# Experts: landed rows are copied to TensorE's source tile by a transfer on GpSimd's queue instead of by VectorE

## What was changed

`place` moves from VectorE to GpSimd: the copy of one half of `landing` to `xg` (128 x 1024 float32, 0.5 MB) becomes a DMA from SBUF to SBUF on GpSimd's queue. GpSimd waits for the gather of that block and for the turn of the block before, and issues it behind the gather of the block after. TensorE and the next gather wait for its landing (`placed`, 16 for each transfer) where they waited for VectorE's copy (`moved`). VectorE no longer touches the rows.

```diff
@@ -1692,7 +1692,7 @@
         hid_high, hid_low = sb("hid_high", [P, KF, P]), sb("hid_low", [P, KF, P])
         ig_now, is_now = ([sb(f"{n}{q}", [P, 1], I32) for q in range(2)] for n in ("ig_now", "is_now"))
         gathered, added = ([sem(s, f"{name}_{n}{q}") for q in range(2)] for n in ("gathered", "added"))
-        rows_in, moved, y_free = (sem(s, f"{name}_{n}") for n in ("rows_in", "rows_moved", "y_free"))
+        placed, place_seen, y_free = (sem(s, f"{name}_{n}") for n in ("rows_placed", "place_seen", "y_free"))
         turned, xh_ready, xl_ready = (sem(s, f"{name}_{x}") for x in ("turned", "xh_ready", "xl_ready"))
         gu_done, silu_ready, hid_ready, hid_turned = (sem(s, f"{name}_{x}") for x in ("gu_done", "silu_ready", "hid_ready", "hid_turned"))
         hh_ready, hl_ready, down_done, y_ready = (sem(s, f"{name}_{x}") for x in ("hh_ready", "hl_ready", "down_done", "y_ready"))
@@ -1740,10 +1740,13 @@
                     pool.indirect_dma_start(landing[:, q * D:(q + 1) * D], None, mo.rows, bass.IndirectOffsetOnAxis(ap=ig_now[q][:, 0:1], axis=0),
                                             bounds_check=T - 1, oob_is_err=False).then_inc(gathered[q], 16)
 
-                def landed(q, n):
+                def place(q, n, turns):
 
                     pool.wait_ge(gathered[q], 16 * n)
-                    pool.sem_inc(rows_in, 1)
+                    if turns is not None:
+                        pool.wait_ge(turned, turns)
+                    pool.sem_inc(place_seen, 1)
+                    pool.dma_start(xg[:, :], landing[:, q * D:(q + 1) * D]).then_inc(placed, 16)
 
                 def free_y(q, n):
 
@@ -1769,22 +1772,23 @@
                 pool.wait_ge(y_zero, 1)
                 for i in range(2):
                     pool.dma_start(mo.spare[64 * i:64 * i + 64, :], y_blk[0:64, i * D:(i + 1) * D]).then_inc(added[i], 16)
-                landed(0, 1)
-                landed(1, 1)
+                place(0, 1, None)
                 free_y(0, 1)
-                pool.wait_ge(moved, 1)
+                pool.wait_ge(placed, 16)
                 gather(2, 0)
+                place(1, 1, 2)
                 end = first_block(pool, E)
                 pairs = end >> 1
                 with pool.Fori(0, pairs) as j:
                     for q in range(2):
                         g = 2 * j + q
                         scatter(g, q, g + 1, j + 1 + q)
-                        pool.wait_ge(moved, g + 2)
+                        pool.wait_ge(placed, 16 * (g + 2))
                         gather(g + 3, 1 - q)
-                        landed(q, j + 2)
+                        place(q, j + 2, 2 * (g + 2))
                         free_y(1 - q, j + 1 + q)
-                landed(0, pairs + 2)
+                pool.wait_ge(gathered[0], 16 * (pairs + 2))
+                pool.wait_ge(placed, 32 * (pairs + 1))
                 scatter(2 * pairs, 0, 2 * pairs + 1, pairs + 1)
                 free_y(1, pairs + 1)
                 scatter(2 * pairs + 1, 1, 2 * pairs + 2, pairs + 2)
@@ -1831,7 +1835,7 @@
                         pe.matmul(to, x_hi, R(of_k(w_lo, k)), start=False, stop=False)
                         last = pe.matmul(to, x_lo, R(of_k(w_hi, k)), start=False, stop=(k == KD - 1))
                     last.then_inc(gu_done, 1)
-                    pe.wait_ge(moved, g + 2)
+                    pe.wait_ge(placed, 16 * (g + 2))
                     turn()
                     down(g, r)
                     pe.wait_ge(hid_ready, g + 1)
@@ -1850,7 +1854,7 @@
                     return hi
 
                 pe.reg_mov(slot_before, 0)
-                pe.wait_ge(moved, 1)
+                pe.wait_ge(placed, 16)
                 turn()
                 experts(pe, expert)
                 down(first_block(pe, E), (E - 1) % RAW)
@@ -1924,12 +1928,6 @@
                     k = slice(4 * i, 4 * i + 4)
                     dve.tensor_tensor(R(xg_low[:, k, :]), bx[i].rearrange("p (k n) -> p k n", k=4), xg_high[:, k, :], ALU.subtract).then_inc(xl_ready, 1)
 
-                def place(g):
-
-                    dve.wait_ge(rows_in, g + 1)
-                    dve.wait_ge(turned, 2 * g)
-                    dve.tensor_copy(xg[:, :], landing[:, bass.ds((g & 1) * D, D)]).then_inc(moved, 1)
-
                 def take_hidden(g):
                     dve.wait_ge(hh_ready, g + 1)
                     dve.tensor_tensor(R(hid_low[:, :, :]), bh[:, 0:F].rearrange("p (k n) -> p k n", k=KF), hid_high[:, :, :], ALU.subtract).then_inc(hl_ready, 1)
@@ -1940,7 +1938,6 @@
                     dve.tensor_tensor(hid[:, :], bgu[:, F:2 * F], silu[:, :], ALU.mult).then_inc(hid_ready, 1)
                     take(g + 1, 0)
                     take(g + 1, 1)
-                    place(g + 2)
 
                 def expert(e, b, ep, last, lo):
                     if not last:
@@ -1953,12 +1950,9 @@
 
                 dve.memset(both_y, 0.0).then_inc(banks_zero, 1)
                 dve.memset(bh, 0.0).then_inc(banks_zero, 1)
-                dve.wait_ge(rows_in, 1)
-                dve.tensor_copy(xg[:, :], landing[:, 0:D]).then_inc(moved, 1)
                 cut(0, 0)
                 take(0, 0)
                 take(0, 1)
-                place(1)
                 experts(dve, expert)
                 take_hidden(first_block(dve, E))
 
```

## The program it belongs to

```python
def body(acc, xs):
    rows, rw, e = xs            # 128 token numbers, their weights, one expert
    xb = hpad[rows]             # 128 rows x 1024, float32
    y = (jax.nn.silu(xb @ we_gate[e]) * (xb @ we_up[e])) @ we_down[e]
    return acc.at[rows].add(y * rw[:, None].astype(y.dtype)), None
acc, _ = lax.scan(body, jnp.zeros((nt + 1, D), hf.dtype), (row_tok, row_w, block_e))
```

## Where the time went without the edit

| what | value |
|---|---|
| median of 3 runs | 3131.33 us (3129.58 to 3132.32) |
| profiled execution, its own time | 3128.74 us |
| its span, and mean granted TensorE clock | 3127.0 us, 0.915 |
| TensorE busy | 2696.8 us (86%) |
| VectorE busy | 1746.7 us (56%) |
| ScalarE busy | 1241.8 us (40%) |
| GpSimd busy | 1042.4 us (33%) |
| HBM over the span | 165 GB/s |

### Its profile

One profiled execution on the slowest core, in us unless ns is written; L12 is line 12 of the kernel. 1 busy time (PEld: TensorE's weight loads), 2 busy tenths in 40 slices (PEclk: granted clock), 3 DMA queues, 4 the chain that ended last, 5 costly groups with the idle time before them and its releaser, 6 DMA issues. The chain is left out here.

```text
span 3127.0 us, 39919 instructions
## 1 busy us (share of the span) xinstructions
PE 2696.8 (86%) x12102; PEld 1960.0 (63%) x12103; DVE 1746.7 (56%) x2591; ACT 1241.8 (40%) x1753; POOL 1042.4 (33%) x1119
## 2 busy tenths in 40 slices
PE   5999989787679999999999939958968999965997
PEld 2455446574267877777777737745745666754776
DVE  3767767654266678677786624545462111445663
ACT  2320124520055567566665623236122111215653
POOL 0860022124444445454453421384120000105432
PEclk8999975797789999999999979979989999977999
DMA  6430010323268789899898655000202111326972
GB/s 247 148 138 1 27 54 1 139 81 131 85 230 283 241 282 318 268 311 312 268 343 253 206 159 171 7 28 2 43 14 61 41 41 42 148 115 214 311 231 46
DMA packets 162929, 472.13 MB, mean 151 GB/s; under 512 B 38637, under 2 KB 67937, under 8 KB 142073
## 3 DMA queue, kind: packets, MB, share of 16 engines
q1 hardware_dynamic: 116576, 358.25, 30.5%
q0 software_dynamic: 44704, 108.22, 15.1%
q10 hardware_dynamic: 1544, 4.33, 0.3%
HBM read 419.82 MB, written 95.81 MB: 165 GB/s over the span
## 5 line engine op out<-in xcount | busy, mean ns | idle before, releaser
L1830 PE MATMUL psum<-moe_high,moe_xg_high 128*128 128x512 f32 x960 | 390.6, 407 | 21.8 <-DVE moe_xg_low L1925 11.8
L1832 PE MATMUL psum<-moe_high,moe_xg_low 128*128 128x512 f32 x960 | 378.7, 394 | 0.0
L1831 PE MATMUL psum<-moe_low,moe_xg_high 128*128 128x512 f32 x960 | 376.1, 392 | 0.0
L1920 DVE TENSOR_TENSOR moe_low<-moe_raw,moe_high 128x2048 fp32r<-128x2048 f32 x160 | 359.2, 2286 | 13.1 <-ACT moe_high L1865 12.9
L1865 ACT ACTIVATE moe_high<-moe_raw 128x2048 fp32r<-128x2048 f32 x160 | 297.8, 1917 | 0.2 <-DMA moe_raw<-in_w_e_up 0.2
L1817 PE MATMUL psum<-moe_high_down,moe_hid_high 128*128 x488 | 204.4, 419 | 41.7 <-DVE moe_hid_low L1935 41.6
L1830 PEld LDWEIGHTS psum<-moe_high,moe_xg_high 128*128 128x128 f32 x960 | 182.1, 190 | 59.2 <-issue 24.8
L1832 PEld LDWEIGHTS psum<-moe_high,moe_xg_low 128*128 128x128 f32 x960 | 181.3, 189 | 43.1
L1831 PEld LDWEIGHTS psum<-moe_low,moe_xg_high 128*128 128x128 f32 x960 | 182.2, 190 | 36.1
L1877 ACT ACTIVATE moe_y_blk<-psum,row_w 128x1024 f32 x124 | 138.0, 1113 | 143.9 <-PE psum L1819 143.9
L1761 POOL DMA_INDIRECT moe_second<-moe_y_blk,moe_is_now x48 | 120.8, 2517 | 219.5 <-ACT moe_y_blk L1877 215.5
(11 more groups left out here) (599 smaller groups left out, 5625.1 us busy)
## 6 DMA issues: line engine op xcount, KB each, us to landing
moe_raw<-in_we_gate SPq DMA_DIRECT2D x64, 1024.0 KB
moe_raw<-in_we_up SPq DMA_DIRECT2D x64, 1024.0 KB
moe_raw<-in_we_down SPq DMA_DIRECT2D x64, 1024.0 KB
x<-in_w_ada POOLq DMA_DIRECT2D x16, 1024.0 KB
moe_raw<-in_w_e_gate SPq DMA_DIRECT2D x16, 1024.0 KB
moe_raw<-in_w_e_up SPq DMA_DIRECT2D x16, 1024.0 KB
moe_raw<-in_w_e_down SPq DMA_DIRECT2D x16, 1024.0 KB, 8.6
w_ring<-in_w_in SPq DMA_DIRECT2D x12, 1024.0 KB, 8.6
```

Source lines behind the costliest of these rows:

```text
L1830: pe.matmul(to, x_hi, R(of_k(w_hi, k)), start=(k == 0), stop=False)
L1831: pe.matmul(to, x_hi, R(of_k(w_lo, k)), start=False, stop=False)
L1832: last = pe.matmul(to, x_lo, R(of_k(w_hi, k)), start=False, stop=(k == KD - 1))
L1920: dve.tensor_tensor(R(low[:, at:at + 2048]), raw[r][:, part], hi, ALU.subtract).then_inc(w_low, 1)
```

## Expected

The prediction took TensorE to set the pace in the first mixture. From 3131 us it took 15 us for VectorE's relief and added 126 us for late turns and 38 us in the second mixture: 3280 us, range 3140 to 3400 us.

## On the chip

The edit cost 6.2% of the run time.

| what | before | after |
|---|---|---|
| median | 3131.82 us (3129.58 to 3137.09) | 3328.06 us (3323.75 to 3331.24) |
| ratio after to before | | 1.0624 (95% interval 1.0608 to 1.0639) |
| span of the profiled execution | 3127.0 us | 3329.5 us |
| mean granted TensorE clock | 0.915 | 0.897 |
| TensorE busy | 2696.8 us | 2753.4 us |

The change costs 196.2 us. In the two traces the first mixture is 166.7 us longer and the second 36.4 us, 203.1 us together, which is all of the 202.5 us between the spans.

What follows compares the result with a forecast made beforehand.

Steps and rivals of the forecast that it cites:

- That the transfer would be late, and by how much: First mixture, TensorE's turn: the transfer to xg ends 2.6 us late in half of 97 blocks, costing 126 us.
- Why it would be late: GpSimd's queue, assumed to keep order: the transfer stands behind that block's scatter and gather, ending at 1015.6 against 1012.96 us.
- The 10.24 us: A second-mixture scatter's time from issue to landing, applied to the scatter issued at 1002.56 us, so ending at 1012.8.
- the sum: Whole kernel: 3131 - 15 + 126 + 38 = 3280 us; sizes called uncertain, since the delay shifts the scatters too.
- 1.4 us each: GpSimd's transfers behind the scatter: 0.52 MB take 1.4 us at 375 GB/s, a rate with all engines at work.
- 9 tenths in several slices: Second mixture: the DMA engines also had little room, a remark beside the 38 us term.
- VectorE's relief: First mixture: without copy and wait the low hidden part comes earlier; half of TensorE's 29.6 us wait, 15 us, gained.
- The second mixture: There the next scatter stands behind the new transfer: 27 blocks times 1.4 us, 38 us lost.
- The way to the other side: Transfer lands within 5.5 us, past the scatter's open writes; no turn late, 29.6 us back, 3102 us; faster given 0.09.

## Looking back

### Why the prediction was right in its direction and range, and where it missed

The main cause of the measured 196.2 us: TensorE's next block now reaches it by a transfer, and that transfer, with the scatter and the gather ahead of it, has to share the 16 DMA engines with the weights of the experts, so in about half of the blocks it lands after TensorE has finished its products. With an eighth of the weight bytes in both kernels (most of the weights left out of the result) the change cost 32.0 us (3151.39 against 3119.38 us), so 164 of the 196 us hang on the traffic of the weights.

**That the transfer would be late, and by how much.** The prediction gave it 5.5 us between the gather's issue and the turn, and 2.6 us of lateness in half of the 97 blocks of the first mixture, 126 us. Measured between 950 and 1990 us: 48 of 89 turns waited, 136.3 us together, 2.8 us each. That turns would wait, in about half of the blocks and for some 2.6 us each, held. There was luck in the 2.6 us. Worked out from the trace for these 48 turns (medians), TensorE was ready 7.4 us after the transfer's issue and turned 10.0 us after it, where the prediction had 5.5 us and 8.1 us: both were some 2 us short, and their difference came out right.

**Why it would be late.** The prediction had it stand in GpSimd's queue behind a scatter that takes 10.24 us to land. This step failed as the main reason. With the transfer moved to ScalarE's own queue, free of scatters and gathers, the kernel still took 3270.55 us and TensorE still waited 166.8 us before its turns. With the transfer ahead of the gather it took 3283.58 us. In that run each gather lost its lead, and GpSimd waited 238.7 us for gathers to land before it issued the transfers, so its 44.5 us say little of the order by itself. The 57.5 us that ScalarE's queue gave back are for the place in the queue and the work on GpSimd together. The traffic of the weights, directly and by making the scatter and the gather slow, is worth the most. The direct part shows on ScalarE's queue: the transfer's last packet came 8.5 us (median) after its issue with all weights and 4.0 us with an eighth of them, and TensorE was ready 8 us after the issue. How the rest divides between the order and the slow scatter and gather stays open.

Both play a part: with few weights 22.2 us of waits stayed in the first mixture, and only with few weights and ScalarE's queue together there were none there after the start. The 10.24 us that the prediction took from the trace already held the weights' share: in the kernel before with an eighth of the weights no scatter of the second mixture took more than 7.7 us to land. That is why the sum came out near with the wrong reason. The prediction also gave the gather and the new transfer 1.4 us each, as if they had all the engines to themselves. It said that the engines had little room in the second mixture, "9 tenths in several slices" (the slices there are 6, 9, 7 and 2; the nines are in the first mixture), and gave that no term of its own. In the trace of the changed kernel, 97.6% of the engines' time between 1312.5 and 1319.4 us is the weights', while a scatter issued at 1313.88 us has moved nothing; its first packet came 5.7 us after its issue, against 3.3 us with an eighth of the weights (median).

The Trainium skill, DMA: Bandwidth & Descriptors, section "Issuing engines are not separate DMA queues", says that transfers started by ScalarE, SyncE or GpSimd end up on the same 16 engines and interleave. The 166.8 us on ScalarE's queue agree with it.

**VectorE's relief.** The prediction took 15 us, half of what TensorE waited for the low hidden part. All of it came back and more: 35.3 us of idle time in front of the down products (41.7 to 6.4 us over the span), and 13.8 us in front of the gate and up products (21.8 to 8.0 us). Part of it is only that TensorE now stops elsewhere, so that VectorE has time to catch up: with an eighth of the weights, where TensorE hardly stopped, the wait for the low hidden part fell from 31.0 us with VectorE's copy to 22.2 us without it, 8.8 us where 15 us were forecast.

**The second mixture.** 38 us were forecast, because the next scatter would stand behind the new transfer; it grew by 36.4 us. The reason was another: GpSimd's wait for a scatter to land fell from 64.0 to 21.3 us, and TensorE's wait before the turn rose from 14.7 to 55.5 us, as in the first mixture. That 38 us came so near was luck.

**What the sum left out.** TensorE's own busy time rose by 56.6 us for the same 12102 instructions. Its turns took 1.04 us for eight where they came in time, and 1.97 us after an idle stretch of 3.74 us at 1328.50 us, with a granted clock of 0.50, which is the lower of the two levels, 1.2 against 2.4 GHz. Not every stop did this: of the 48, 18 were followed by such a slow turn, while after a stop of 3.39 us at 1193.9 us the turn still took 1.09 us. Between 1000 and 1800 us the mean granted clock fell from 1.00 to 0.94:

```profile
1000.00:1800.00 800.00, 684.51 (x3112) 555.72 (x3111) 458.77 (x412) 447.76 (x481) 318.20 (x336) 0.94 0.86 289
```

The same stretch of the kernel before:

```profile
1000.00:1800.00 800.00, 766.47 (x3691) 626.35 (x3691) 574.49 (x565) 516.64 (x565) 381.84 (x322) 1.00 0.85 277
```

This is the term that was missing, and it is about the 48 us between the 3280 us forecast and the 3328 us measured, but only because two other misses nearly cancelled: the waits before the turn grew by 31 us more than the 126 and 38 us forecast for them, and 34 us more than the 15 us came back elsewhere. The account closes: 194.8 us more before the turns (29.7 to 224.5 us), 35.3 and 13.8 us less elsewhere, 56.6 us more of busy time, 202.3 us in all, against 202.5 us between the spans. The 194.8 us include the starts of the two mixtures, where the first block's transfer had to pass the first experts' weights: 24.0 and 24.3 us, where it was 15.1 and 14.7 us before.

**The way to the other side**, that the transfer would land within the 5.5 us: in the second mixture, the only one for which the profile gives them, its landings came 2.9 to 12.4 us after the issue, with a median of 5.4 us. Many turns were in time, 41 of 89 between 950 and 1990 us, and the others set the pace. The estimate by the Trainium skill, DMA: Bandwidth & Descriptors, section "Anatomy of one DMA — SWDGE (gpsimd) path" (2.0 us and 436 KB for each further us), is 3.2 us for 0.52 MB. The shortest landing here, 2.9 us, is near it, and the median of 5.4 us is not; the measurement decides.

**That it is the waiting and not the bytes.** With VectorE's copy kept and a transfer of the same size added that nobody in the main loop but GpSimd waits for, the kernel took 3167.34 us against 3130.7 us. So the load on the engines and on GpSimd's program is worth some 37 us of the 196. The added transfer is not quite the same one: it writes to DRAM, 2 KB at a time, where the other goes from SBUF to SBUF.

### What to carry to other kernels

A copy of 0.69 us on an engine that is not the bottleneck is cheap, and a DMA in its place turns a fixed time into one that depends on everything else in flight: 2.9 to 12.4 us here. Before a link of a double-buffered chain is given to a DMA, compare the slack of that link with the landing times of transfers that already run under the same load, not with bytes over bandwidth, and add what TensorE's clock loses after some of its stops. Another queue helps little where the engines themselves are taken (57.5 of 196.2 us here); a second `xg` buffer, so that the transfer has a block more of time, would be the thing to try, and was not tried.

### What the runs showed of the hardware that was not expected

- A scatter issued while weights were in flight began late. Worked out from the DMA packet records between 950 and 1850 us, for the scatters at whose issue no packet of GpSimd's queue was open: the first packet came 3.3 us (median of 43, at most 3.4 us) after the start of the issue with an eighth of the weights, and 4.1 us (median of 25, up to 6.3 us) in the changed kernel with all of them.
- A transfer that ScalarE issued on its own queue was held too: 2.8 us (median) from issue to its first packet with all weights, 1.2 us with an eighth.
- Seven eighths of the weight traffic from the fifth expert of each mixture on, some 198 MB (358.25 to 160.07 MB on SyncE's queue), could be taken from the kernel before for a gain of 12 us, and even that goes with one block fewer in the second mixture (123 for 124). The first mixture, from its first turn to its last, stayed within 2 us (953.0 and 951.1 us). The cost of this traffic was hidden until TensorE waited for a transfer.
